# Hybrid GLA and convolution layer on eight cores: another order of the first loads and blocks, and sample row products paired on column halves

**Trace summary.** How to read it: one execution, slowest core, us unless ns; L and a number is a source line. 1 busy time by engine, 2 the same in 40 slices (tenths; PEclk the granted TensorE clock), 3 DMA queues, 4 the chain that set the end, 5 groups by cost and what they waited for, 6 DMA issues and landing times.

```text
span 1351.8 us, 21608 instructions; the slowest of 8 cores (1343.9 to 1351.8 us)
## 1 busy us (share of the span) xinstructions
PE 1276.9 (94%) x7456; PEld 677.6 (50%) x7456; DVE 669.5 (50%) x1234; ACT 489.3 (36%) x1086; POOL 112.2 (8%) x212
## 2 busy tenths in 40 slices
PE   0589999999999999999999999999999999999997
PEld 0345455445555555555555454455554445555443
DVE  1688676445666667533333249722224542122587
ACT  1587384334555555311111129911110001111233
POOL 2001001010000000101211100100000011000000
PEclk9789999999999999999999999999999999999999
DMA  9947413043222223624685555322231025223122
GB/s 202 213 125 182 69 16 74 6 47 76 40 48 40 48 40 48 110 40 65 91 150 84 83 112 197 63 40 39 32 45 19 0 35 86 45 32 40 64 116 102
DMA packets 62178, 100.22 MB, mean 74 GB/s; under 512 B 22812, under 2 KB 26012, under 8 KB 62072
## 3 DMA queue, kind: packets, MB, share of 16 engines
q0 software_dynamic: 29952, 54.21, 27.1%
q1 hardware_dynamic: 32120, 44.62, 11.1%
HBM read 138.41 MB, written 10.27 MB: 110 GB/s over the span
## 4 chain that ended last, share of the span: by engine, by line
PE 79%; DVE 7%; DMA 6%; issue 4%; ACT 3%; DVEq 0%; SPq 0%; ACTq 0%; POOLq 0%
PE psum L765 77%; DMA sb_wring<-wfm 4%; DVE sb_arena L1356 3%; PE psum L768 2%; ACT sb_arena L1118 1%; DMA sb_arena<-xm 1%; DVE sb_arena L1474 1%; ACT sb_tmpB L1118 1%; DVE sb_arena L1364 1%; DVE sb_arena L1360 1%; ACT sb_rstd L1118 1%; DMA sb_wring<-w_mod 0%; DVE sb_arena L1361 0%; DVE sb_tmpB L1360 0%; DVE sb_wring L1356 0%
## 5 line engine op out<-in xcount | busy, mean ns | idle before, releaser
L765 PE MATMUL psum<-sb_arena,sb_wring 128*128 128x384 bf16 (+4 forms) x4480 | 820.3, 342 | 9.6 <-ACT sb_arena L1118 6.2
L765 PEld LDWEIGHTS psum<-sb_arena,sb_wring 128*128 128x128 bf16 x4480 | 432.4, 98 | 376.8 <-issue 22.8
L1118 ACT ACTIVATE sb_tmpB<-psum 128x384 f32<-128x384 f32 (+1 forms) x264 | 140.4, 533 | 583.9 <-PE psum L765 557.4
L765 PE MATMUL psum<-sb_wring,sb_arena 128*128 128x512 bf16 (+2 forms) x1596 | 349.6, 377 | 1.0 <-DVE sb_arena L1367 1.0
L1356 DVE TENSOR_TENSOR sb_arena<-psum,sb_tmpB 128x384 bf16<-128x384 f32 (+5 forms) x238 | 136.2, 580 | 295.0 <-PE psum L765 284.8
L765 PEld LDWEIGHTS psum<-sb_wring,sb_arena 128*128 128x128 bf16 (+1 forms) x1596 | 155.7, 99 | 179.3 <-issue 5.3
L1738 POOL DMA_DIRECT2D sb_wring<-wfm x128 | 69.9, 554 | 761.4 <-PE psum L765 564.5
L1356 DVE TENSOR_TENSOR sb_tmpB<-psum,sb_tmpB 128x384 f32<-128x384 f32 (+2 forms) x80 | 47.8, 598 | 160.1 <-PE psum L765 160.1
L1118 ACT ACTIVATE sb_arena<-sb_arena 128x1024 bf16<-128x1024 f32 (+3 forms) x64 | 68.0, 1064 | 71.4 <-DVE sb_arena L1356 61.6
L1118 ACT ACTIVATE sb_arena<-psum 128x256 bf16<-128x256 f32 (+5 forms) x143 | 69.0, 496 | 67.8 <-PE psum L765 44.8
L1356 DVE TENSOR_TENSOR sb_arena<-psum,sb_arena 128x512 f32<-128x512 f32 (+1 forms) x104 | 71.4, 687 | 35.5 <-PE psum L765 35.3
(11 more groups left out here) (98 smaller groups left out, 528.6 us busy)
## 6 DMA issues: line engine op xcount, KB each, us to landing
sb_wring<-wfm POOLq DMA_DIRECT2D x128, 256.0 KB, 7.9
sb_arena<-xm SPq DMA_DIRECT2D x29, 512.0 KB, 11.8
sb_arena<-xp SPq DMA_DIRECT2D x16, 512.0 KB, 12.5
sb_wring<-w_mod POOLq DMA_DIRECT2D x32, 256.0 KB, 7.6
ym<-sb_arena SPq DMA_DIRECT2D x16, 512.0 KB, 2.6
sb_wring<-w_ffn_out POOLq DMA_DIRECT2D x22, 256.0 KB, 4.2
sb_wring<-w_in POOLq DMA_DIRECT2D x16, 256.0 KB, 11.9
sb_wring<-w_o POOLq DMA_DIRECT2D x8, 256.0 KB, 9.7
```

Source lines behind the costliest of these rows:

```text
L765: return eng.matmul(out, lhsT=lhsT, rhs=rhs, start=start, stop=stop)
L1118: return eng.activation(out=out, in_=in_, func=func, **kw)
```

**Timings so far.**

| | us |
|---|---|
| median of 3 runs | 1355.15 (1352.48 to 1355.65) |
| the profiled execution | 1353.37 |
| its span on the slowest core (core 3) | 1351.8 |
| PE busy | 1276.9 (94%) |
| DVE busy | 669.5 (50%) |
| ACT busy | 489.3 (36%) |
| matmuls with an operand of 64 columns, 512 columns moving (92 of them) | 20.8 |

**Reference program.**

```python
def layer(x, c, S0, conv_prev, p):
    mod = (c @ w_mod + b_mod)[:, None, :]
    sh1, sc1, g1, sh2, sc2, g2 = jnp.split(mod, N_MOD, axis=-1)
    h = rmsnorm(x, norm1_g) * (1 + sc1) + sh1
    m, S_new, buf = token_mixer(h, S0, conv_prev, ...)
    x = x + g1 * m
    h = rmsnorm(x, norm2_g) * (1 + sc2) + sh2
    gt, upv = jnp.split(h @ w_ffn_in, 2, axis=-1)
    x = x + g2 * ((jax.nn.silu(gt) * upv) @ w_ffn_out)
    return x, S_new, buf

def token_mixer(h, ...):          # per head: S_t = diag(a_t) S_{t-1} + k_t^T v_t, o_t = q_t S_t
    q, k, v, g, a, cb, cc, ch, ga, gb = jnp.split(h @ w_in, ...)
    la = log_sigmoid(a @ w_alpha + b_alpha) / 16
    S_new, o = gla_recurrence(q, k, v, la, S0)
    o = rmsnorm(o) * gla_norm_g * silu(g)
    y_a = o @ w_gla_out
    y_b = (cb * causal_conv(cc * ch)) @ w_conv_out
    return (sigmoid(ga) * y_a + sigmoid(gb) * y_b) @ w_o, S_new, new_buf
```

**Change tried.** Two changes in one. First, the start: the second block's rows are now loaded when the second key weight tile has landed (before: when the fourth modulation tile had), the folds, gates and keys of the first block come ahead of the second block's norm, and the order in which steps of the first round are mixed follows from it. Second, the two column halves of the sample tile's products are issued in turn, one to the lower and one to the upper 64 columns of the array (and so 64 partitions of the result), each in a bank of its own, both given free at the end; the engines that read the second half read it from partitions 64 to 127.

```diff
+def half_row(t, hf):
+    return 64 * hf if t == NPT else 0
...
     step("waload")
-    begin(1, (md_units[3].full,))
     take(md, 4)
     run(norm_t(0))
-    take(md, 4)
-    run(nas[1])
-    take(md, 3)
-    run(norm_t(1))
     run(md)
     wk = []
     for h in range(NH):
         wk.append(wload("k", h))
         held.add(wk[h].i)
-    begin(2, (md_units[15].full,))
+    begin(1, (wk[1].full,))
+    begin(2)
+    state = pre_state()
+    gates = [None] + [pre_gate(pb) for pb in range(1, NPB)] + [iter(())] * NBK
+
+    step("fold_a", bank())
+    step("pg_a", bank(), 0)
+    ts_ = [tmp.take(h) for h in range(NH)]
+    for h in range(NH):
+        step("pg_h", bank(), ts_[h], 0, h)
+    for h in range(NH):
+        step("fold_h", bank(), wk[h], h)
+        if h % 2:
+            step("pg_scan", ts_[h - 1], 0, h - 1)
+            step("pg_scan", ts_[h], 0, h)
+    step("pg_car", 0)
+    run(pre_keys(0, wk))
+    step("halo")
+    run(nas[1])
+    run(norm_t(1))
     begin(3)
-    state = pre_state()
-    gates = [pre_gate(pb) for pb in range(NPB)] + [iter(())] * NBK
-    step("fold_a", bank())
-    run(gates[0])
...
-    for h in range(NH):
-        step("fold_h", bank(), wk[h], h)
-    step("halo")
-    take(nas[2], 5)
     for s_ in range(0, NBK - 2):
         none = iter(())
-        go("GKGGGGKKKSSGkTTTnkkkTnnn" if s_ == 0 else ...
+        if s_ == 0:
+            take(gates[1], 5)
+            take(nas[2], 5)
+        go("GSSTTTnTnnn" if s_ == 0 else ...
            S=scaled(s_ + 2),
-           K=pre_keys(s_, wk) if s_ < NPB else none,
+           K=pre_keys(s_, wk) if 0 < s_ < NPB else none,
...
+            def sample_rows(bs, parts):
+                for i, (lhsT, rhs) in enumerate(parts):
+                    for hf, b in enumerate(bs):
+                        ins = mm(psf(b)[64 * hf:64 * hf + 64, :], lhsT, rhs(hf), i == 0, i == len(parts) - 1)
+                return ins
...
-            def f2(b, us, part, t, hf):
+            def f2(b, us, part, t, hf, bs):
                 c0, R = tile_cols(t)
+                if bs:
+                    if hf == 0:
+                        for b in bs:
+                            for ev in b.prev:
+                                q.wait_ge(*at(ev))
+                        for j in range(11):
+                            q.wait_ge(*at(("act", part, j, TGRP[t])))
+                        sample_rows(bs, [(actT[:, j, c0:c0 + R], lambda hf, j=j: wrow(us[j], hf * 512, 512)) for j in range(11)]).then_inc(
+                            *pe_full.sig(bs[0].full, bs[1].full, *[u.free for u in us]))
+                    return
```

More of the change, by code:

```diff
@@ L315, in g_gen @@
         for t in range(17):
+            bs = [bank(), bank()] if t == NPT else None
             for hf in range(2):
-                b = bank()
-                step("g", b, tmp.take(), wg, t, hf)
+                b = bs[hf] if bs else bank()
+                step("g", b, tmp.take(), wg, t, hf, bs)
                 yield
@@ L339, in gla @@
                 st[a]["vt"] = vtr.take()
[L340 to L343, removed]
+                bs = [mbank(), mbank()] if a == NPT else None
+                for hf in range(2):
+                    step("gla_V", bs[hf] if bs else mbank(), st[a]["vt"], wv, a, hf, bs)
+                    yield
             if b is not None:
@@ L445, in ffn2 @@
         for t in range(17):
+            bs = [bank(), bank()] if t == NPT else None
             for hf in range(2):
-                step("f2", bank(), us, part, t, hf)
+                step("f2", bs[hf] if bs else bank(), us, part, t, hf, bs)
                 if part == 1 and hf == 0 and t > 0:
@@ L498, in scaled @@
         yield
-    for h in range(NH):
-        step("fold_h", bank(), wk[h], h)
-    step("halo")
-    take(nas[2], 5)
     for s_ in range(0, NBK - 2):
         none = iter(())
-        go("GKGGGGKKKSSGkTTTnkkkTnnn" if s_ == 0 else "KkGSSnkKnGGKGGGKTnkkTTnTn" if s_ < NPB else "kkkSknCSnnCTCTTTnnCC",
+        if s_ == 0:
+            take(gates[1], 5)
+            take(nas[2], 5)
+        go("GSSTTTnTnnn" if s_ == 0 else "KkGSSnkKnGGKGGGKTnkkTTnTn" if s_ < NPB else "kkkSknCSnnCTCTTTnnCC",
            S=scaled(s_ + 2),
-           K=pre_keys(s_, wk) if s_ < NPB else none,
+           K=pre_keys(s_, wk) if 0 < s_ < NPB else none,
            G=gates[s_ + 1],
@@ L939, in qk, with g_ @@
                 ins.then_inc(*pe_full.sig(b.full, *([w.free] if g == NG - 1 else [])))
-            def g_(b, t_, wg, t, hf):
+            def g_(b, t_, wg, t, hf, bs):
                 c0, R = tile_cols(t)
+                if bs:
[3 more added lines that the diff above has]
+                                q.wait_ge(*at(ev))
+                        sample_rows(bs, [(hT[:, k, c0:c0 + R], lambda hf, k=k: wrow(wg[k], hf * 512, 512)) for k in range(KT)]).then_inc(
+                            *pe_full.sig(bs[0].full, bs[1].full, *[w.free for w in wg]))
+                    return
                 for ev in b.prev:
@@ L947, in g_ @@
                     ins = mm(psf(b)[0:R, :], hT[:, k, c0:c0 + R], wrow(wg[k], hf * 512, 512), k == 0, k == KT - 1)
-                ins.then_inc(*pe_full.sig(b.full, *([w.free for w in wg] if (t, hf) == (16, 1) else [])))
+                ins.then_inc(*pe_full.sig(b.full))
             def gla_A(bA, bB, sm, t):
@@ L962, in gla_A, with gla_V @@
                 ins.then_inc(*pe_full.sig(bB.full))
-            def gla_V(b, vt, wv, t, hf):
+            def gla_V(b, vt, wv, t, hf, bs):
                 c0, R = tile_cols(t)
+                if bs:
+                    if hf == 0:
+                        for b in bs:
+                            for ev in b.prev:
+                                q.wait_ge(*at(ev))
+                        sample_rows(bs, [(hT[:, k, c0:c0 + R], lambda hf, k=k: wrow(wv[k], hf * 512, 512)) for k in range(KT)]).then_inc(
+                            *pe_full.sig(bs[0].full, bs[1].full))
+                    return
                 for ev in b.prev:
@@ L1059, in proj @@
                 c0, R = tile_cols(t)
+                if t == NPT:
+                    for b in bs:
+                        for ev in b.prev:
+                            q.wait_ge(*at(ev))
+                    for k in range(KT):
+                        q.wait_ge(*at(("mT", k, TGRP[t])))
+                    sample_rows(bs, [(mT[:, k, c0:c0 + R], lambda hf, k=k: wrow(wo[k], hf * 512, 512)) for k in range(KT)]).then_inc(
+                        *pe_full.sig(bs[0].full, bs[1].full, *[w.free for w in wo]))
+                    return
                 for hf, b in enumerate(bs):
@@ L1066, in proj @@
                         ins = mm(psf(b)[0:R, :], mT[:, k, c0:c0 + R], wrow(wo[k], hf * 512, 512), k == 0, k == KT - 1)
-                    ins.then_inc(*pe_full.sig(b.full, *([w.free for w in wo] if (t, hf) == (16, 1) else [])))
+                    ins.then_inc(*pe_full.sig(b.full))
             def n2_t(bs, xn, t):
@@ L1100, in f2 @@
                     ins = mm(psf(b)[0:R, :], actT[:, j, c0:c0 + R], wrow(us[j], hf * 512, 512), j == 0, j == 10)
-                ins.then_inc(*pe_full.sig(b.full, *([u.free for u in us] if (t, hf) == (16, 1) else [])))
+                ins.then_inc(*pe_full.sig(b.full))
             do = dict(mod_fm=mod_fm, mod_rows=mod_rows, mod_flip=mod_flip, norm_t=norm_t, fold_a=fold_a, fold_h=fold_h, pg_a=pg_a, pg_h=pg_h,
@@ L1210, in s0_load, with g_ @@
                     ins.then_inc(*act_done.sig(("s0_scaled", s)))
-            def g_(b, t_, wg, t, hf):
-                R = tile_cols(t)[1]
+            def g_(b, t_, wg, t, hf, bs):
+                R, p0 = tile_cols(t)[1], half_row(t, hf)
                 q.wait_ge(*at(b.full))
@@ L1216, in g_ @@
                     q.wait_ge(*at(ev))
-                act(tmpB[0:R, t_.i, :], psf(b)[0:R, :], AF.Silu).then_inc(*act_done.sig(b.free, t_.full))
+                act(tmpB[0:R, t_.i, :], psf(b)[p0:p0 + R, :], AF.Silu).then_inc(*act_done.sig(b.free, t_.full))
             def gla_A(bA, bB, sm, t):
@@ L1222, in gla_A, with gla_V @@
                 act(kdtm[sm.i][0:R, :], psb(bB)[0:R, 0:512], AF.Copy).then_inc(*act_done.sig(bB.free, ("kdtm_g", t)))
-            def gla_V(b, vt, wv, t, hf):
-                R = tile_cols(t)[1]
+            def gla_V(b, vt, wv, t, hf, bs):
+                R, p0 = tile_cols(t)[1], half_row(t, hf)
                 q.wait_ge(*at(b.full))
-                act(vtm[vt.i][0:R, hf * 512:(hf + 1) * 512], psf(b)[0:R, :], AF.Copy).then_inc(*act_done.sig(b.free, ("vtm", t, hf)))
+                act(vtm[vt.i][0:R, hf * 512:(hf + 1) * 512], psf(b)[p0:p0 + R, :], AF.Copy).then_inc(*act_done.sig(b.free, ("vtm", t, hf)))
             def gla_N(o, so, t, hs):
@@ L1672, in proj @@
                         q.wait_ge(*at(("gB_part", 0, s_, hf)))
-                    tt(tmpA[hf][0:R, :], psf(b)[0:R, :], gB1[0:R, ty, hf * 512:(hf + 1) * 512], ALU.mult).then_inc(*dve_done.sig(b.free, ("pa", t, hf)))
```

(3 more changed lines are left out.)

**Outcome.** The kernel needs nearly the same time, 0.19% more.

| | before | after |
|---|---|---|
| median, us | 1355.15 | 1357.7 |
| ratio to before | | 1.0019 (95%: 1.0011 to 1.0026) |
| profiled execution, us | 1353.37 | 1357.59 |
| spans of the 8 cores, us | 1343.9 to 1351.8 | 1346.7 to 1356.1 |
| PE busy, us | 1276.9 | 1271.4 |

The change makes the kernel 0.19% slower, 2.6 us by the ratio (1355.15 x 0.0019). PE does less work, and the kernel ends later. (The rows on PE are of the slowest core, core 3 before and core 0 after; on core 3 the 92 matmuls took 11.4 us after.)

What follows compares the result with a forecast made beforehand. The prediction took nearly all of the span as bound by PE (94% busy), except waits in the first 100 us. It summed 1355 - 7 (pairs) - 5 (start) = 1343 us, range 1337 to 1350.

Steps and rivals of the forecast that it cites:

- the new start: At the kernel's start: later loading of the second block's rows moves DVE and ACT work, the keys, ahead; counted 5 us.
- the paired matmuls of the sample tile: Sample tile's products: narrow matmuls on different columns run side by side; the places sum to 7.9 us, counted as 7.
- The weights and the first block come 6 to 8 us forward: Start: loading the second block's rows later brings key weights and first block's work 6 to 8 us forward.
- The second block's gate input comes about as late as before (66.5 us), with the first block's keys done: Start: second block arrives near 53 us; its gate input, read at 66.46 before, comes about as late, first block's keys done.
- VectorE's and ScalarE's work moved ahead is the gain, 5 us: From 70 us on DVE and ACT are nearly full; moving the keys ahead saves 4 to 6 us, counted 5.
- The rival: Start: second block's squares and scalings cost 8 us on full DVE and ACT, pairs run serially: 1360; slower given 0.03.
- gates: Sample tile's gates: 16 matmuls, paired, save about 8 x 226 ns = 1.8 us.
- values: Sample tile's values: 16 matmuls, paired, save about 8 x 226 ns = 1.8 us.
- output projection: Sample tile's projection: 16 matmuls, paired, save about 8 x 226 ns = 1.8 us.
- channel product, part 0: Sample tile's channel product, part 0: 22 matmuls, paired, save 2.5 us.
- channel product, part 1: Kernel's end: as many matmuls as part 0, but DVE takes the second half behind other work, so nothing is gained.

**Why the prediction was wrong.**

The prediction was 1343 us, faster by 12, with a range of 1337 to 1350. Measured were 1357.7 us, 0.19% slower than before (0.11 to 0.26%). Both terms of its sum failed: the new start was to give 5 us and cost about 7, the paired matmuls of the sample tile were to give 7 and gave 3.5.

**The main cause.** The new start costs 7.5 us. It loads the second block's rows later and runs the first block's gates and keys ahead of the second block's norm. In the profile the first step behind the start's rounds comes at 158.1 us instead of 150.6 (median of eight cores), and with the new start alone the kernel was 0.53% slower (0.31 to 0.75%), 7.2 us. The larger part of it is the place of two blocks' squares in ScalarE's order (ScalarE squares a block's rows and makes from them `rstd`, for which VectorE's scaling and then PE's transposes wait):

- Before, ScalarE squared the second block's rows at 38 to 42 us, under the transfers, and the third block's at 58 to 62. In the changed plan it stood idle for 6.56 us, began the second block's squares only behind the exponential of the first block's keys (58 us), stood idle for 4.63 us more, and reached the third block's squares at 77.4, behind the second block's gates. PE's transposes of the third block moved from 75.8 to 83.3 us.
- With both sets of squares moved into the two idle times of 6.56 and 4.63 us, and nothing else changed, the start ended 4.8 us earlier and the kernel's ratio to before fell from 1.0019 to 0.9989. The third block's alone gave 3.5 us, the second block's alone 1.6.
- The other part, as far as the runs tell, is that the first block's keys, done ahead, were what VectorE and PE had to do while the second block's gates waited for ScalarE. With the keys put back among them (and the squares freed by that), 6.6 of the 7.5 us came back, 1.8 more than by moving the squares alone. The last 0.9 us is no more than the 0.8 and 1.0 us by which kernels with the same start differed at this point.

The trace shows ScalarE working through its instructions in their planned order. With the squares moved ahead, core 3 squared its first rows of the second block at 50.15 us and its last rows of the third at 63.6; in the changed kernel it did so at 58.4 and 80.5, behind instructions that were waiting. The Trainium skill, Perfetto Trace Analysis, section Tensor Engine Instruction, says: "ACT/DVE/GPSIMD are strict FIFO" (first in, first out). By that rule, the trace agrees: no square passed the waiting exponential.

**Step by step.**

- *The weights and the first block come 6 to 8 us forward.* Right, even 9: a modulation tile came after 0.8 to 1.5 us of wait once the first block's rows were in, the gates began at 42.2 instead of 51.2, the keys at 48.1 instead of 62.7. One row was misread on the way: the wait of 5.1 us for a modulation tile, put down to the second block's rows, is there without them, too (4.96 us at 22.9), under the load of the first block. The tiles that came beside the second block's rows had waited 2.6 to 3.1 us.
- *The second block's gate input comes about as late as before (66.5 us), with the first block's keys done.* This is the step that failed: it came at 71.2 us. I took the rows' landing time (near 53 us, which was close: where ScalarE asked for them first, the last were in at 52 to 57 us) as what set it, and did not follow ScalarE's queue: squares behind the keys' exponential, then rstd, scaling, transposes and their copies, each waiting for the last, with nothing beside them.
- *VectorE's and ScalarE's work moved ahead is the gain, 5 us.* It was the other way. From 40 to 100 us VectorE was busy 39.1 us instead of 46.0. Work moved ahead of one point was paid for with idle time behind it. Before, two blocks at different stages filled each other's waits.
- *The rival: the second block's norm lands in the full stretch and costs 8 us, pairs run one behind the other, 1360.* Its size for the start came near, 7.5 us, and its reason was half right: the work did leave the time of the transfers, but the stretch it landed in was not full. It had been emptied, and the cost is latency. The pairs did run side by side. Its 1360 was no sum either: 1355 and 8 make 1363, so that it lies near the measured time says nothing for it.
- *The late load by itself.* It held nothing up in the changed kernel: the squares began at 58.4 us, when the rows were in. It limits what an earlier place of the squares can give: with only the second block's squares first, ScalarE waited for rows 0.3 to 3.8 us at a time on six cores, the keys' exponential started about 1 us later on three (58.4 us against 57.3 on core 0), and the start ended at 156.5 to 157.4 us on the five cores with the longer waits and at 153.9 to 155.2 on the other three. What the new order would take with the early load was not measured.

**The pairs.** Matmuls on two column halves do run side by side: a group of 16 fell from 3.64 to 1.92 us, all 92 from 20.8 to 12.0 us. The Trainium skill, TensorE: Matmul & The Clock Gate, section Measured speedup vs the span model, lists 2.38 times for three column tiles of 32; the traces here agree in kind, with 1.9 times for two of 64. But the sum took 7 us for them, and with the pairs alone the kernel was 0.26% faster (0.03 to 0.48%), 3.5 us (0.4 to 6.5). By place, from the traces (the gates by the stretch from the start's end to the step ahead of the values, 159 us before and 157 with the pairs; the values by their group and the one ahead of it on core 2, 5.12 and 5.03 us; the channel product by the stretch from the sample tile's projection to the end, 491.2 and 489.1 us, less what the projection gave):

| place | counted | found |
|---|---|---|
| gates | 1.8 | 1.7 |
| values | 1.8 | 0.1 (1.7 on one core) |
| output projection | 1.8 | 0.15 |
| channel product, part 0 | 2.5 | about 2 |
| channel product, part 1 | 0 | 0 |

The found terms add up to about 4 us. At the gates the stretch was 2.4 us shorter on cores 0 to 3, but 0.7 of that is not the pairs': before, the clock was granted at 0.98 there from 200 to 240 us, and with the new start alone, without pairs, the same 0.7 us was gone.

At the projection PE waited 1.51 us for VectorE right behind the shorter group: VectorE is busy 8.8 to 9.4 of 10 us there. The first four terms were sized by PE's 94% over the whole span, and this one needed its own stretch. At the values the clock was granted at 0.66 over 5 us (a mean of its levels 1.2 and 2.4 GHz) on core 2, where it had been 1.00; it fell while PE was on the eight matmuls ahead of the pairs, which took 1.97 us instead of 1.48, and the pairs took 3.06 us instead of 1.92. The sum had every place at one clock. The part 1 term was forecast right, from VectorE's rows.

**What stays open.** Why the clock falls at the values on most cores is not known. It comes with the pairs and not with the new start: with the new start alone it stayed at 1.00 on all eight cores. It falls ahead of the values' own pairs, and which of the others brings it was not tried. Nor was the new order with the early load, or a plan with the first block ahead, squares in the idle times, and the keys' exponential ahead of the third block's squares.

**What to carry to other kernels.**

When steps are moved ahead in an in-order plan, follow each engine's own queue across the move: what was filling whose wait, and what small instruction (here a square that feeds an rstd) now stands behind one that waits. An engine's share of busy time in a stretch is a property of the present order and does not hold for the new one. And a saving on PE is worth its length only in a stretch where PE ends last; read the engine behind it first.

**What the runs showed of the hardware.**

- Matmuls of 128x512 on alternate column halves of 64 took 0.12 us each (1.92 us for 16) against 0.23 one after the other (3.64 us for 16).
- A saving on PE can bring a lower clock with it. Behind a wait of 1.97 us, the same in both kernels, the same 8 matmuls of 128x384 took 1.48 us before and 1.97 us on core 2 with the pairs alone, and the granted clock, 1.00 before, was 0.66 over the 5 us that hold them and the pairs behind. It fell with matmuls running, not in the wait. That took back nearly all that the pairs saved there, on seven of eight cores; on the eighth the clock stayed at 1.00 and the stretch was 1.7 us shorter. In two kernels without pairs the clock stayed at 1.00 there on all eight cores.
